# A one-layer encoder block on eight cores: both gates ahead of the sums over x, half of the attention's probabilities turned later, weight slabs loaded by four into a ring of 32

## The chip, the cores and the metric

The kernel runs on the 8 NeuronCores of one Trainium2 chip. Each core computes 64 of the 512 tokens, end to end, and no core waits for another. All matrices are float32. The metric is the device time of the slowest core, in microseconds, as a median of runs.

## The reference

For x of 512 x 1024, with weights in float32:

```python
h = rms_norm(x, mix_norm)
aq, ak, av, rq, rk, rv, rg, gate_a, gate_r = split(h @ w_in)      # 512,128,128,512,512,512,512,1024,1024
attn_out = gqa_attention(rope(rms_norm(aq)), rope(rms_norm(ak)), av) @ w_attn_o   # 8 heads of 64, 2 key heads
ry = bidirectional_retention(rope(rq), rope(rk), rv, decay)       # 4 heads of 128
ret_out = (group_norm(ry) * ret_norm_gain * silu(rg)) @ w_ret_o
x = x + (sigmoid(gate_a) * attn_out + sigmoid(gate_r) * ret_out) @ w_out
x = x + square(relu(rms_norm(x, mlp_norm) @ w_up)) @ w_down       # 1024 -> 4096 -> 1024
x = x + sigmoid(rms_norm(x, ple_norm) @ w_ple_gate) * (p @ w_ple)
return rms_norm(x, final_norm)
```

## The kernel before

**The weights.** Every weight that a core needs is streamed from HBM once, as 128 slabs of 128 x 1024 float32 (512 KB each), into a ring in SBUF (`raw_slabs`) of `RING` = 34 slots. The slabs lie in HBM in the order of use: keys and values (2), queries (8), retention keys (4), retention gate (4), first output gate GA (8), second output gate GR (8), retention values RV (4), attention output AO (4), embedding PLE (2), retention output RO (4), output projection (8), then up and down projections of the MLP (64), and the last gate PG (8). The HBM tensor is laid out by `GROUP` = 2 slabs, so that one DMA of `group_load` (L241) moves 1 MB in rows of 8 KB per partition. All loads are issued by SyncE (SP) in order. From slab 34 on, a load first waits until `s_used`, the count of slabs that TensorE is done with, is at least s - RING + GROUP = s - 32 (L243). The first slabs (`first_load`) and the last ones (L262, L267) are loaded singly, the very last in two halves.

**TensorE's order is written out by hand.** `own_slab` (L293) multiplies the core's 64 tokens by one slab: two matmuls of 512 columns, one for each half of the output channels, side by side in the array; on the chip each float32 matmul is two instructions, so a slab is four rows of L297. Around the change the order is: retention gate (L425), the turns (transposes) of probabilities 2 and 3 (`turn_probs`), `ret_scores(3)`, GA slabs 0 to 3, attention values PV (L447), GA slabs 4 to 7, `sums_over_x(0)`, GR 0 to 3, `sums_over_x(1)`, GR 4 to 7, RV (L476), AO (L490), PLE (L492), the turn of the normed retention output `y_n` (L495), RO (L500). `sums_over_x(a)` multiplies x by the retention probabilities `rp_t` of two of the four heads, so 64 instructions of 128 columns each time; VectorE scales each finished bank by the norm's gain into `z_t` (L999), and the RV slabs then multiply `z_t`.

**VectorE and ScalarE** follow by semaphores. After RV, VectorE makes the group norm of the retention output (L1004 to L1020) and sets `s_ry`. ScalarE copies turned probabilities out of PSUM (L667), takes the sigmoids of the gates (L682, L684) and copies `o_t` and `ry_t` (L680, L686).

**The end.** After the last down slab (S_DN3 + 7 = slab 119) VectorE adds the residual (L1065), TensorE turns it, VectorE scales it (L1044), and the last gate runs in three column groups, `PG_GROUPS` (L574 to L594): the first uses slabs 120 to 123, the second 124 and 125, the third 126 and 127. For each group ScalarE takes the sigmoid (L711), VectorE adds (L1077, L1079), ScalarE squares and sums (L716). TensorE adds up the sums (L547), VectorE makes the reciprocal root (`rsqrt_of_sum`, L765 to L782), both engines scale half of the output each, and two DMAs store it.

## Time and profile before

| | us |
|---|---|
| Median of 2 runs (224.38 to 225.23) | 224.81 |
| The profiled execution's own time | 225.64 |
| Its span, slowest core (core 1) | 224.0 |
| Spans of the eight cores | 220.4 to 224.0 |
| TensorE busy in the span | 196.1 (88%) |
| VectorE, ScalarE busy | 65.6, 37.8 |
| HBM read by the core | 69.40 MB |

The profile is one execution. What the table calls busy for TensorE includes matmuls whose ends are modelled, so 88% is not 88% of its peak. The span is 1.6 us short of the execution's own time, which is 0.8 us above the median.

### The profile page before, as it was taken

How to read it: one execution, taken by the hardware profiler on the slowest of the kernel's cores; microseconds unless marked ns; L12 is line 12 of the kernel's file. 1: busy time of each engine (PE TensorE's matmuls, PEld its weight loads, DVE VectorE, ACT ScalarE, POOL GpSimd, SP SyncE). 2: the span in 40 equal slices, each digit the busy share in tenths (PEclk: the TensorE clock that was granted, in tenths of full speed). 3: DMA queues.
4: the chain of work that ended last, by engine and by line, in shares of the span. 5: the costliest groups of instructions: out<-in, count | busy, mean ns of one | idle time of the engine just before them, and what ended most of it. 6: DMA issues, size and time to landing. Idle time of an engine off the chain costs nothing.

```text
span 224.0 us, 3029 instructions; the slowest of 8 cores (220.4 to 224.0 us)
## 1 busy us (share of the span) xinstructions
PE 196.1 (88%) x1052; PEld 104.0 (46%) x1052; DVE 65.6 (29%) x211; ACT 37.8 (17%) x75; POOL 0.9 (0%) x8
## 2 busy tenths in 40 slices
PE   7599999999999999999996879999999576466870
PEld 7476963444546746878722323333333122121570
DVE  0320768887888230202071320000000000001353
ACT  0443019031036611000101010211020010000141
POOL 1000000000000000000000000000000000000000
PEclk9979999999999999999999999999999999999995
DMA  4899999999999999999999999999999999999601
GB/s 114 200 385 312 332 351 332 342 338 350 328 344 339 353 326 341 329 316 339 344 316 355 336 350 334 348 338 348 336 345 338 354 331 309 339 331 351 240 13 47
DMA packets 10866, 69.85 MB, mean 312 GB/s; under 512 B 1346, under 2 KB 1762, under 8 KB 2916
## 3 DMA queue, kind: packets, MB, share of 16 engines
q1 hardware_dynamic: 10512, 69.50, 92.1%
q10 hardware_dynamic: 340, 0.17, 0.3%
q8 instruction: 9, 0.15, 0.2%
q14 instruction: 5, 0.04, 0.1%
HBM read 69.40 MB, written 0.26 MB: 311 GB/s over the span
## 4 chain that ended last, share of the span: by engine, by line
PE 61%; DMA 19%; SPq 13%; DVE 2%; issue 2%; ACT 1%; DVEq 0%; ACTq 0%
PE bank L297 23%; DMA raw_slabs<-in_slabs 19%; SPq L244 13%; PE bank L364 12%; PE bank L326 7%; PE bank L463 7%; PE bank L302 3%; PE bank L586 2%; PE bank L431 2%; PE bank L485 2%; PE bank L373 2%; PE bank L407 1%; PE bank L450 1%; PE bank L340 0%; DVE x_gained L1034 0%
## 5 line engine op out<-in xcount | busy, mean ns | idle before, releaser
L297 PE MATMUL bank<-raw_slabs,x_gained 128*64 128x512 f32 x256 | 57.6, 596 | 3.0 <-DMA raw_slabs<-in_slabs 2.5
L297 PE MATMUL bank<-raw_slabs,x_all 128*64 128x512 f32 x128 | 30.0, 598 | 9.0 <-DMA raw_slabs<-in_slabs 9.0
L297 PEld LDWEIGHTS bank<-raw_slabs,x_gained 128*64 128x64 f32 x256 | 18.3, 137 | 35.6 <-issue 35.1
L364 PE MATMUL bank<-x_gained,raw_slabs 128*128 128x512 f32 x64 | 28.3, 595 | 0.0
L297 PEld LDWEIGHTS bank<-raw_slabs,x_all 128*64 128x64 f32 x128 | 9.0, 136 | 27.6 <-issue 27.6
L1065 DVE SCALAR_TENSOR_TENSOR x_gained<-bank,small,x_own 128x256 f32<-128x256 f32 x2 | 0.9, 480 | 67.9 <-PE bank L297 67.9
L364 PEld LDWEIGHTS bank<-x_gained,raw_slabs 128*128 128x128 f32 x64 | 11.8, 190 | 15.0 <-issue 15.0
L326 PE MATMUL bank<-raw_slabs,x_gained 128*128 128x256 f32 x64 | 15.8, 404 | 2.9 <-DMA raw_slabs<-in_slabs 2.5
L463 PEld LDWEIGHTS bank<-work_b,x_all 128*128 128x128 f32 x128 | 14.4, 192 | 1.6 <-issue 1.6
L326 PEld LDWEIGHTS bank<-raw_slabs,x_gained 128*128 128x128 f32 x64 | 12.4, 199 | 5.8 <-issue 4.1
L463 PE MATMUL bank<-work_b,x_all 128*128 128x128 f32 x128 | 14.8, 277 | 0.0
L999 DVE TENSOR_TENSOR work_a<-bank,parameters_a 128x512 f32<-128x512 f32 x4 | 2.8, 692 | 22.6 <-PE bank L463 22.6
L792 DVE TENSOR_TENSOR x_gained<-bank,parameters_a 128x512 f32<-128x512 f32 x8 | 5.2, 686 | 13.8 <-PE bank L302 13.8
L699 ACT ACTIVATE work_b<-bank 128x512 f32<-128x512 f32 x4 | 2.4, 598 | 38.8 <-PE bank L297 38.8
L586 PE MATMUL bank<-raw_slabs,x_gained 128*64 128x128 f32 (+1 forms) x96 | 7.6, 310 | 0.9 <-DMA raw_slabs<-in_slabs 0.5
L297 PE MATMUL bank<-raw_slabs,attn_keys_values 128*64 128x512 f32 x32 | 7.3, 594 | 0.7 <-ACT attn_keys_values L686 0.7
L586 PEld LDWEIGHTS bank<-raw_slabs,x_gained 128*64 128x64 f32 x96 | 6.0, 137 | 2.1 <-issue 1.5
L308 PE MATMUL bank<-attn_keys_turned 128*128 128x128 f32 x20 | 4.6, 428 | 1.5 <-DVE attn_keys_turned L784 1.5
L302 PEld LDWEIGHTS bank<-made_on_chip,work_b 128*128 128x128 f32 x36 | 3.9, 142 | 4.2 <-issue 4.2
L302 PE MATMUL bank<-made_on_chip,work_b 128*128 128x128 f32 x36 | 5.4, 280 | 0.0
L302 PE MATMUL bank<-made_on_chip,x_all 128*128 128x128 f32 x32 | 5.4, 332 | 0.0
L302 PEld LDWEIGHTS bank<-made_on_chip,x_all 128*128 128x128 f32 x32 | 5.1, 181 | 0.4 <-issue 0.2
(157 smaller groups left out, 147.2 us busy)
## 6 DMA issues: line engine op xcount, KB each, us to landing
raw_slabs<-in_slabs SPq DMA_DIRECT2D x62, 1024.0 KB, 26.7
x_all<-in_x_all SPq DMA_DIRECT2D x4, 512.0 KB, 10.9
raw_slabs<-in_slabs SPq DMA_DIRECT2D x3, 512.0 KB, 11.2
raw_slabs<-in_slabs SPq DMA_DIRECT2D x2, 256.0 KB, 28.4
parameters_b<-in_par_b SPq DMA_DIRECT2D x1, 154.0 KB, 12.7
out_x<-x_own SPq DMA_DIRECT2D x1, 128.0 KB, 1.9
out_x<-x_own ACTq DMA_DIRECT2D x1, 128.0 KB, 2.1
key_angles<-in_par_k ACTq DMA_DIRECT2D x1, 18.0 KB, 9.5
```

The costliest lines, as they stand in the source:

```text
L244: sp.dma_start(raw[:, s % RING:s % RING + GROUP, :], slabs[s // GROUP].rearrange("p (a n) -> p a n", a=GROUP)).then_inc(s_slab[s % RING // ...
L297: m = pe.matmul(ps[bank][hh * TOK:(hh + 1) * TOK, :], lhs, raw[:, s % RING, hh * C:(hh + 1) * C], start=first, stop=last)
L302: return pe.transpose(ps[bank][:, at:at + P], src, ident)
L308: pe.matmul(ps[3][:, 0:P], warm_in, warm_in, start=True, stop=True)
L326: m = pe.matmul(ps[4 + t // 2][:, t % 2 * 256:t % 2 * 256 + 256], xg[:, k, t * P:(t + 1) * P], raw[:, S_AKV + j, kk * 256:(kk + 1) * 256], ...
L364: m = pe.matmul(ps[2 + h % 2][:, :], raw[:, s % RING, k * P:(k + 1) * P], xg[:, k, :], start=k == 0, stop=k == KD - 1)
L373: m = pe.matmul(ps[h // 2][:, at:at + TOK], rk_t[:, h % 2, t * P:(t + 1) * P], q_t[:, 256 + h * TOK:256 + (h + 1) * TOK], start=True, stop ...
L431: m = pe.matmul(ps[2][hh * TOK:(hh + 1) * TOK, 0:256], own_h(2 * j + kk), raw[:, s % RING, c0:c0 + 256], start=j == 0 and kk == 0, stop=j ...
L463: m = pe.matmul(bank[:, k % 4 * P:(k % 4 + 1) * P], x_tok[:, t, k * P:(k + 1) * P], rp_t[:, t, a * P:(a + 1) * P], start=t == 0, stop=t == ...
L485: m = pe.matmul(ps[4][hh * TOK:(hh + 1) * TOK, a * P:(a + 1) * P], z_t[:, k, h * TOK:(h + 1) * TOK], raw[:, s % RING, c0:c0 + RHD], start= ...
L586: m = pe.matmul(ps[bank][hh * TOK:(hh + 1) * TOK, 0:width], turned[:, n // 2, n % 2, :], raw[:, s % RING, c0:c0 + width], start=n == 0, st ...
L792: dve.tensor_tensor(xg[:, 4 * b:4 * b + 4, t * P:(t + 1) * P], by_block(ps[2 * (t % 2) + b]), by_column(b), ALU.mult).then_inc(s_xg, 1)
```

## The change

GROUP goes from 2 to 4 and RING from 34 to 32: `group_load` moves four slabs (2 MB, rows of 16 KB), its semaphore rises when all four have landed, and it waits for `s_used` of at least s - 28. Slabs 2 and 3 are loaded singly at the start, slabs 124 to 126 singly at the end. On TensorE, GA and GR run whole before the sums over x; the sums over x are one pass of 256 columns (all four heads) over four banks of two blocks each; each RV slab waits for its own bank of z (`s_z`, j + 1). The turns of probabilities 2 and 3 go behind RV, into banks 7 and 0; PLE is moved ahead of AO (in HBM too), PV behind PLE into bank 3, the turn of `y_n` ahead of AO. ScalarE takes the first gate's sigmoid ahead of its copies of probabilities 2 and 3, and the second gate's ahead of the copy of `o_t`. `y` and `y_n` move to another room. At the end the last group's sum of squares is made by VectorE with an accumulating SCALAR_TENSOR_TENSOR in place of ScalarE's, and three TENSOR_SCALAR of `rsqrt_of_sum` become SCALAR_TENSOR_TENSOR.

The diff, cut to its core:

```diff
-RING = 34
-
-GROUP = 2
+RING = 32
+
+GROUP = 4
...
-S_AO = S_RV + 4
-S_PLE = S_AO + 4
-S_RO = S_PLE + 2
+S_PLE = S_RV + 4
+S_AO = S_PLE + 2
+S_RO = S_AO + 4
...
-Z_BANKS = ((5, 6), (7, 0))
+Z_BANKS = (5, 6, 7, 0)
+
+P_BANKS = (4, 5, 7, 0)
...
+        y, y_n = (room_a[:, n * 256:(n + 1) * 256] for n in range(2))
...
-            group_load(2)
+            first_load(2)
+            first_load(3)
...
-            turn_probs(2)
-            turn_probs(3)
...
-            gate_slabs(S_GA, 3, (0, 1, 2, 3))
-
-
-            pe.wait_ge(s_pte, 4)
-            for t in range(NT):
-                for v in range(KV):
-                    m = pe.matmul(ps[4][v * HD:(v + 1) * HD, 0:2 * P], akv[:, t, P + v * HD:P + (v + 1) * HD],
-                                  p_t[:, t, v, :, :], start=t == 0, stop=t == NT - 1)
-            m.then_inc(s_pv, 1)
-
-            gate_slabs(S_GA, 3, (4, 5, 6, 7))
-
-            def sums_over_x(a):
-
-                pe.wait_ge(s_rp, 2 * a + 2)
-                for b in range(2):
...
-                            m = pe.matmul(bank[:, k % 4 * P:(k % 4 + 1) * P], x_tok[:, t, k * P:(k + 1) * P],
-                                          rp_t[:, t, a * P:(a + 1) * P], start=t == 0, stop=t == NT - 1)
-                    m.then_inc(s_zm, 1)
-
-            sums_over_x(0)
+            gate_slabs(S_GA, 3, range(KD))
...
-            gate_slabs(S_GR, 2, (0, 1, 2, 3))
-            sums_over_x(1)
-            gate_slabs(S_GR, 2, (4, 5, 6, 7))
-
-
-            pe.wait_ge(s_z, 4)
-            pe.wait_ge(s_ote, 1)
+            gate_slabs(S_GR, 2, range(KD))
+
+
+            pe.wait_ge(s_rp, RH)
+            pe.wait_ge(s_pte, 2)
+            for b, bank in enumerate(Z_BANKS):
+                for k in (2 * b, 2 * b + 1):
+                    for t in range(NT):
+                        m = pe.matmul(ps[bank][:, k % 2 * 256:k % 2 * 256 + 256], x_tok[:, t, k * P:(k + 1) * P],
+                                      rp_t[:, t, :], start=t == 0, stop=t == NT - 1)
+                m.then_inc(s_zm, 1)
+
...
+                pe.wait_ge(s_z, j + 1)
...
+            turn_probs(2)
+            turn_probs(3)
+            for k in range(2):
+                own_slab(S_PLE + k, 6, p_own[:, k, :], k == 0, k == 1)
+
+
+            pe.wait_ge(s_pte, 4)
+            pe.wait_ge(s_gate, 1)
+            for t in range(NT):
+                for v in range(KV):
+                    m = pe.matmul(ps[3][v * HD:(v + 1) * HD, 0:2 * P], akv[:, t, P + v * HD:P + (v + 1) * HD],
+                                  p_t[:, t, v, :, :], start=t == 0, stop=t == NT - 1)
+            m.then_inc(s_pv, 1)
+
+            pe.wait_ge(s_ry, 1)
+            for a in range(2):
+                m = turn(4, a * P, y_n[:, a * P:(a + 1) * P])
+            m.then_inc(s_ryt, 1)
+
+            pe.wait_ge(s_ote, 1)
             for k in range(4):
                 own_slab(S_AO + k, 1, o_t[:, k * TOK:(k + 1) * TOK], k == 0, k == 3)
-            for k in range(2):
-                own_slab(S_PLE + k, 6, p_own[:, k, :], k == 0, k == 1)
-
-            pe.wait_ge(s_ry, 1)
-            for a in range(2):
-                m = turn(7, a * P, y_n[:, a * P:(a + 1) * P])
-            m.then_inc(s_ryt, 1)
...
+            act.wait_ge(s_used, S_GA + 8)
+            act.activation(s_ga, ps[3][:, :], ACT.Sigmoid, scale=r_own).then_inc(s_gate, 1)
...
-            act.wait_ge(s_pv, 1)
-            act.copy(o_t, ps[4][:, 0:256]).then_inc(s_ote, 1)
-            act.wait_ge(s_used, S_GA + 8)
-            act.activation(s_ga, ps[3][:, :], ACT.Sigmoid, scale=r_own).then_inc(s_gate, 1)
             act.wait_ge(s_used, S_GR + 8)
             act.activation(s_gr, ps[2][:, :], ACT.Sigmoid, scale=r_own).then_inc(s_gate, 1)
+
+            act.wait_ge(s_pv, 1)
+            act.copy(o_t, ps[3][:, 0:256]).then_inc(s_ote, 1)
             act.wait_ge(s_ryt, 1)
-            act.copy(ry_t, ps[7][:, 0:256]).then_inc(s_ryte, 1)
+            act.copy(ry_t, ps[4][:, 0:256]).then_inc(s_ryte, 1)
...
-            final_square_sum(2)
...
-                step(dve.tensor_scalar(h, total, y_, y_, ALU.mult, ALU.mult))
+                step(dve.scalar_tensor_tensor(h, total, y_, y_, ALU.mult, ALU.mult))
...
-                step(dve.tensor_scalar(c_, a_, h2, b_, ALU.mult, ALU.add))
-                settle()
-                return dve.tensor_scalar(dst, c_, u, y_s, ALU.mult, ALU.add)
+                step(dve.scalar_tensor_tensor(c_, a_, h2, b_, ALU.mult, ALU.add))
+                settle()
+                return dve.scalar_tensor_tensor(dst, c_, u, y_s, ALU.mult, ALU.add)
...
-                    dve.wait_ge(s_pt, 4)
+                    dve.wait_ge(s_pt, 2)
...
-            for a in range(2):
-                for b in range(2):
-                    dve.wait_ge(s_zm, 2 * a + b + 1)
-                    dve.tensor_tensor(z_t[:, 4 * b:4 * b + 4, a * P:(a + 1) * P], by_block(ps[Z_BANKS[a][b]]), by_column(b),
-                                      ALU.mult).then_inc(s_z, 1)
+            for b, bank in enumerate(Z_BANKS):
+                dve.wait_ge(s_zm, b + 1)
+                dve.tensor_tensor(z_t[:, 2 * b:2 * b + 2, :], ps[bank][:, :].rearrange("p (k n) -> p k n", k=2),
+                                  mix_g[:, 2 * b:2 * b + 2].unsqueeze(2).to_broadcast([P, 2, 256]), ALU.mult).then_inc(s_z, 1)
...
+                if g == 2:
+
+                    dve.scalar_tensor_tensor(x_sq[:, part], xt[:, part], 1.0, xt[:, part], ALU.mult, ALU.mult,
+                                             accum_out=ss[:, S_FIN + 2:S_FIN + 3]).then_inc(s_ss4, 1)
...
-            dve.wait_ge(s_ss3, 1)
+            dve.wait_ge(s_ss4, 1)
...
-        rows(gr), several(rvw, 2), rows(w_attn_o), rows(w_ple), rows(w_ret_o),
+        rows(gr), several(rvw, 2), rows(w_ple), rows(w_attn_o), rows(w_ret_o),
```

## Rows read from the trace of the kernel before

**Rows 1.** Spans and granted clocks by core: slowest, fastest.

```profile
core 1: 224.0 us, clock 0.981
...
core 3: 220.4 us, clock 0.969
```

**Rows 2.** Page, part 2: TensorE clock, DMA share, GB/s, in 40 slices of 5.6 us.

```profile
PEclk9979999999999999999999999999999999999995
DMA  4899999999999999999999999999999999999601
GB/s 114 200 385 312 332 351 332 342 338 350 328 344 339 353 326 341 329 316 339 344 316 355 336 350 334 348 338 348 336 345 338 354 331 309 339 331 351 240 13 47
```

**Rows 3.** Windows of core 1: busy by engine, then clock, DMA share, GB/s.

```profile
10.00:15.00 5.00, 4.52 (x16) 3.62 (x16) 0.74 (x2) 1.22 (x3) 0.00 (x0) 0.66 1.03 387
...
105.00:110.00 5.00, 5.00 (x48) 2.72 (x47) 0.68 (x1) 0.69 (x1) 0.00 (x0) 1.00 1.01 347
```

**Rows 4.** Chain that ended last, in order of time: start us, us, what.

```profile
15.09 1.96 PE bank L326 x8
...
24.37 6.91 PE bank L326 x32
...
97.53 7.34 PE bank L463 x64
...
179.68 33.23 DMA raw_slabs<-in_slabs
```

**Rows 5.** Line L244 in the window 100 to 110 us: the issues, their time to landing.

```profile
L244 SPq DMA_DIRECT2D raw_slabs<-in_slabs x2: 328/328/328, 106.8 to 108.5; - x2
...
DMA to landing us min/median/max: 12.1/12.7/13.3
```

**Rows 6.** TensorE's timeline, core 1, from 170 us on: start us, us, what, idle before.

```profile
170.99 3.60 PE L297 MATMUL bank<-raw_slabs,x_gained 128*64 128x512 f32 x16
...
204.07 1.94 PE L297 MATMUL bank<-raw_slabs,x_all 128*64 128x512 f32 x8 [1.23 <-DMA raw_slabs<-in_slabs]
...
208.16 1.95 PE L586 MATMUL bank<-raw_slabs,x_gained 128*64 128x256 f32 x16 [0.39 <-DVE x_gained L1044]
...
210.60 1.95 PE L586 MATMUL bank<-raw_slabs,x_gained 128*64 128x256 f32 x16
...
213.04 3.71 PE L586 MATMUL bank<-raw_slabs,x_gained 128*64 128x128 f32 x64 [0.49 <-DMA raw_slabs<-in_slabs]
```

**Rows 7.** TensorE's timeline, core 4: last down pair, then slabs 122 and 124.

```profile
202.09 1.94 PE L297 MATMUL bank<-raw_slabs,x_all 128*64 128x512 f32 x8 [0.92 <-DMA raw_slabs<-in_slabs]
...
208.84 1.95 PE L586 MATMUL bank<-raw_slabs,x_gained 128*64 128x256 f32 x16 [0.17 <-DMA raw_slabs<-in_slabs]
...
211.30 3.71 PE L586 MATMUL bank<-raw_slabs,x_gained 128*64 128x128 f32 x64 [0.51 <-DMA raw_slabs<-in_slabs]
```

**Rows 8.** TensorE's timeline, core 1: RV, and the first RO slabs.

```profile
108.29 3.66 PE L485 MATMUL bank<-raw_slabs,work_a 128*64 128x128 f32 x64
...
118.31 3.65 PE L297 MATMUL bank<-raw_slabs,attn_keys_values 128*64 128x512 f32 x16 [0.72 <-ACT attn_keys_values L686]
```

**Rows 9.** VectorE's timeline, core 1: the group norm's last instruction.

```profile
116.61 0.43 DVE L1020 TENSOR_TENSOR work_c<-work_c,work_d 128x256 f32<-128x256 f32 x1
```

**Rows 10.** Timeline of all engines, core 1, from 218 us on.

```profile
218.11 0.31 ACT L716 ACTIVATE work_b<-x_own 128x128 f32<-128x128 f32 x1 [0.89 <-DVE x_own L1079]
218.12 0.29 DVE L1081 TENSOR_TENSOR work_b<-x_own,spread_rows 128x128 f32<-128x128 f32 x1
218.33 0.19 ACT L716 ACTIVATION_READ_ACCUMULATOR work_b<-x_own 128x1 f32 x1
...
219.39 0.28 DVE L772 TENSOR_SCALAR small<-bank,small 128x1 f32<-128x1 f32 x1
...
220.03 0.15 DVE L778 SCALAR_TENSOR_TENSOR small<-small 128x1 f32<-128x1 f32 x1
```

**Rows 11.** TensorE's timeline, core 1, at the start: the first wait for a slab.

```profile
10.20 3.09 PE L326 MATMUL bank<-raw_slabs,x_gained 128*128 128x256 f32 x8 [2.50 <-DMA raw_slabs<-in_slabs]
```

35 lines of the change are left out of this document (15 added, 20 removed).

## The prediction

> **What bounds the kernel now.** I read the spans by core first. The cores share no data, so each runs its own race, and they end between 220.4 and 224.0 us [rows 1]: 1.6% apart with the same program and the same number of bytes. The time is that of the last one.
>
> Then the page in 40 slices. From the third slice to the thirty-seventh the 16 DMA engines are busy over 90% of the time, and move 309 to 385 GB/s [rows 2]. In the windows of 5 us the share is 1.01 at 105 to 110 us, where TensorE is also fully busy [rows 3]. Two things look like the bound, and only one can be. The chain decides it if it is read with care: it runs along TensorE for the first 150 us, but it gets to the DMAs by "slot used, so load issued". Its last long piece is one load, issued at 179.68 us, that lands 33.23 us later [rows 4]. Over 30 us in a queue means that the issue was far from late. The worst place is around 107 us: the two loads issued there land 12.1 and 13.3 us after their issue [rows 5]. A pair is 1 MB, about 3.1 us of stream at 340 GB/s, so even there the queue held some 9 us of other loads, a part of it latency. The stream never starves. TensorE, with 3.60 us for four slabs [rows 6], is late only because the attention and retention work lies ahead: four slabs arrive in 6.2 us at that rate, or in 6.75 on core 4 (202.09 to 208.84 [rows 7]). Over the last 30 us it has caught up and waits for each pair, 1.23 us at 204.07 [rows 6].
>
> So the time is the start, 69.5 MB at the rate that HBM gives, then what must still be done behind the last slabs. Work of TensorE ahead of the catch-up costs nothing as long as the queue stays filled.
>
> **Part 1, the order of TensorE.** The sums over x go from 128 instructions of 128 columns to 64 of 256. Before, 64 take 7.34 us [rows 4], two such passes 14.7 us. For 256 columns the nearest row is 32 instructions in 6.91 us [rows 4], 0.216 each, so 64 take 13.8: 0.9 us less. RV starts without a wait: each slab takes 3.66 / 4 = 0.92 us [rows 8], and z of its bank was ready one pass earlier, except the fourth, which has 2.7 us for a VectorE operation of under 1 us. What was between RV and the turn of `y_n` was AO and PLE; RV ended at 111.95 us [rows 8] and `y_n` was ready at 116.61 + 0.43 = 117.04 [rows 9], 5.1 us later, just hidden. Now two turns (1.0 us), PLE (2 x 0.9) and PV (1.7) lie there, 4.5 us: a new wait of 0.6 us. In return RO does not wait any more for ScalarE's copy of `ry_t` behind the turn: 0.72 us of idle [rows 8] plus about 0.2 around it now lie behind AO. The sum is about -1.1 us for TensorE by the output projection. Its price on the time is nothing in either direction, since the DMA stream covers it: TensorE waits for slabs in the last stretch, and reaching it 1 us earlier adds 1 us of waiting. If that cover were gone, it would be worth the 1.1 us. ScalarE has the copies of probabilities 2 and 3 now behind RV; they lie under PLE.
>
> **Part 2, the ring.** The slots in use just ahead of an issue fall from 32 to 28: four slabs, 6.2 us of queue. The two gates ahead of the sums give some of that back, because `s_used` now stands at 34, not 30, when the sums begin. By hand: GA starts 1.0 us earlier (76.8), 16 slabs take 14.4, the sums end at 105.0, the second RV slab is done at 106.8. Then slab 64 is issued, at the very time at which it is issued now [rows 5]. Behind it lands slab 63, which by the cadence of 1.55 us comes at about 116.4, so the queue still holds over 9 us when the issue comes. Slabs 68 and 72 follow at 111 and 118 us, with 11 us. I cost the ring at nothing; the cover is those 9 us. If it is smaller by all of what a landing takes behind its last byte (a few us at most), it still does not reach zero.
>
> **Part 3, the rate of the stream.** No row shows a row of 16 KB. The nearest are the slices: about 340 GB/s with rows of 8 KB throughout, 309 to 356 from slice to slice [rows 2], with a full queue. What a larger DMA saves per transfer is already covered by other transfers in the queue. A gain or a loss can come only from how HBM takes longer rows. I take zero, as the engines are full already, and as bounds the spread of the cores under one program, 1.6% [rows 1] or 3.4 us either way.
>
> The Trainium skill speaks for a gain here: DMA: Bandwidth & Descriptors, section Anatomy of one DMA, gives each transfer about 2 us fixed plus its bytes at 436 GB/s (fitted there for the GpSimd path). By that, as an estimate, 1 MB takes 4.4 us and 2 MB 6.8, so that a larger group saves 1 us per MB. The trace disagrees, since with a full queue 1 MB already comes every 3.1 us. HBM Reference, section Specifications, of the Trainium skill gives each of two cores of a pair about 358 GB/s, some 5% over what the slices show, which would be all that is left to gain.
>
> **Part 4, the end.** This is where I find a cost. Let T be the landing of slab 119. Now slabs 116 and 117 are done by then, and only the pair 118, 119 is multiplied behind T: 1.94 us [rows 6]. After the change 116 to 119 land together, and all four are multiplied behind T: 3.60 + 0.1 = 3.7 us. So the input of the last gate is ready not 208.16 - 204.07 = 4.09 us behind T but 5.85. That alone would be hidden, as the slabs of the last gate come in later; but slabs 120 to 123 now land together too, at T + 6.8 (208.84 - 202.09 on core 4 [rows 7]), and even the first slab of the group can't be used ahead of that. From there the first column group takes 210.60 - 208.16 = 2.44 us to its second half and 1.95 more [rows 6]: it ends at T + 11.2. Slabs 124 and 125 landed by T + 9.2 (211.30 - 202.09 [rows 7]) and 127 by about T + 12.3, so nothing waits any more, and the 64 instructions of the other two groups, 3.71 us [rows 6], end at T + 14.9. Before they ended at T + 9.2 + 3.71 = T + 12.9 on core 4, and at 213.04 + 3.71 - 204.07 = T + 12.7 on core 1. Plus 2.0 us by core 4; if 120 to 123 land at T + 6.2 (the mean rate), plus 1.6. I take **+1.8 us**.
>
> The tail behind it gets shorter. ScalarE's square ran from 218.11 to 218.52, reading of the accumulator included [rows 10]. VectorE's takes its place; a 128 x 128 operation takes 0.29 [rows 10], so 0.1 less, or nothing if reading its accumulator costs what ScalarE's does. The three instructions of `rsqrt_of_sum` go from 0.28 to 0.15 [rows 10], 0.12 each: 0.36. The sum is **-0.45 us** (-0.3 at least). The other call of `rsqrt_of_sum` lies beside TensorE's last gate and is hidden, with some 0.2 us to spare.
>
> **The sum.** 225.64 + 1.8 - 0.45 = 227.0 for an execution like the profiled one; that one lies 0.83 above the median, so the same +1.35 on 224.81 gives **226.2 us**. From the terms of the end alone, own range 225.5 to 227.0.
>
> **The rivals.** (a) *The stream gains by longer rows.* For it speaks that every slab passes through it; against it that the queue is full already. To come out over 2% faster, under 220.3, the stream has to give 226.2 - 220.3 = 5.9 us of 204, 2.9%, so some 350 GB/s in place of 340. Single slices reach 350 and more, but always with lower ones beside them [rows 2]. At that point the time is 220.3; a gain of 1% gives 224.2. The fixed cost per transfer, above, would be a reason of this kind.
>
> (b) *The stream loses by longer rows,* or the thinner queue lets an engine run dry at 107 us. At the bound of 1.6%, 3.4 us, the time is 229.6, over 2% slower (229.3).
>
> (c) *TensorE's clock falls in the longer waits.* Groups of four make the idle time ahead of each burst 6.2 - 3.6 = 2.6 us instead of 1.23 [rows 6]. The start of this very trace shows what follows such a pause: 2.50 us of idle [rows 11], then a mean clock of 0.66 for 5 us [rows 3], which is the lower of its two levels, 1.2 GHz, most of the time, and 8 instructions take 3.09 us [rows 11] that take 1.96 at 2.4 GHz [rows 4]. Against it: before that pause TensorE had done turns and little else, here it comes from dense bursts, and with 1.2 us of idle the clock stays at full speed [rows 2]. If it hits the burst of 116 to 119, that takes some 2 us more, the last gate starts at T + 7.85, not 6.8, and the time is 227.2. If all the work behind T ran at 1.2 GHz, it would be 5 us more, 231. It decides for "slower" from 3.1 us over my forecast on, that is, when more than 6 us of TensorE's time behind T is at the low clock. The Trainium skill, TensorE: Matmul & The Clock Gate, section HAM oscillation — how this bites in real kernels, tells of a kernel whose array went to the low clock in the wait for each next slice; by that rule (c) would be the forecast, and the trace agrees for the pause at the start alone.
>
> (d) *The change of group at the end costs nothing,* if slabs of one group land so closely that the first ones don't matter: excluded by the semaphore, unless 120 to 123 land early. Then the time is 224.4, the shorter tail alone.
>
> **Chances.** The forecast 0.47; (d) and a small gain of the stream together 0.13, about 224.3; (a) over 2% faster 0.12; (c) 0.18, of which 0.05 slower than 2%; (b) 0.10, of which 0.08. So faster 0.12, same 0.75, slower 0.13; 2% is about what a measurement of this kernel can tell from no change. The range leaves out the far ends of (a) and of (b) and (c): 221.8 to 229.8.
>
> **What would show it.** After the change, TensorE's waits for DMAs in the last 50 us should come in fours, some 2.6 us ahead of 16 instructions of L297, at clock 1.00. The sums over x should be one piece of 13.8 us. The DMA share should stay near 1.0 between 100 and 125 us, and the slices near 340 GB/s; the last long stretch of the last gate should end about 15 us behind the landing of slab 119. The prediction is wrong if the slices move by more than 1.6%, if a DMA share under 0.95 shows near 107 us, or if the clock's row dips before 215 us.

## The result, and the profile after

The changed kernel takes **227.34 us** (median of 24 executions, 225.79 to 230.39), the kernel before 225.59 beside it (23 executions, 224.20 to 228.41). The ratio is 1.008, 95% interval 1.0057 to 1.0104: 1.8 us slower, less than 2%, so "same" by the measure of the forecast. Predicted were 226.2 against 224.81, a ratio of 1.006. In some executions neighbouring cores are granted a lower clock and the time is some per cent longer; the ratios leave those slow executions out.

The spans by core, of the profiled execution (225.79 us as a whole):

```profile
core 1: 223.6 us, clock 0.973
core 2: 223.0 us, clock 0.977
...
core 5: 224.2 us, clock 0.954
core 6: 224.1 us, clock 0.973
```

Before, the slowest was at 224.0 and the fastest at 220.4 [rows 1]; now the fastest is core 0 at 222.4, 1.8 us below the slowest. The slowest core is also the one with the lowest clock, which is the first hint. Part 2 of the page, core 5, TensorE clock, DMA share and GB/s in 40 slices of 5.6 us:

```profile
PEclk9889999999999999999999999999999799799596
DMA  6899999999999999999999999999999999999101
GB/s 147 223 322 401 321 343 330 354 342 342 346 336 346 345 336 345 342 359 321 339 351 333 338 342 342 345 362 333 351 324 345 340 359 336 333 332 335 66 0 47
```

The stream is as full as before and hardly faster: 320 to 360 GB/s, as in [rows 2]. The mean over 60 to 180 us and all cores is 341 GB/s against 339, and over 180 to 200 us, where TensorE waits for slabs, 342 against 332. But the clock's row has dips that [rows 2] does not have: a 7 in slices 32 and 35, and a 5 in slice 38, the last gate (the first slices are low in both). The windows of core 5 (busy time by engine, then granted clock, DMA share, GB/s) show both:

```profile
105.00:110.00 5.00, 5.00 (x64) 3.78 (x61) 1.80 (x9) 1.66 (x3) 0.00 (x0) 1.00 0.99 328
110.00:115.00 5.00, 4.39 (x31) 1.96 (x28) 1.91 (x9) 1.23 (x3) 0.00 (x0) 1.00 1.01 354
...
205.00:210.00 5.00, 4.21 (x24) 2.78 (x25) 0.87 (x3) 0.53 (x2) 0.00 (x0) 0.70 0.59 219
210.00:215.00 5.00, 5.00 (x44) 3.48 (x44) 1.94 (x11) 0.47 (x1) 0.00 (x0) 0.62 0.02 9
```

At 105 to 110 us the share is 0.99 (1.01 in [rows 3]). The one issue of that stretch, four slabs at 105.9 us, lands 13.7 us later, where the pairs of [rows 5] took 12.1 and 13.3. Four slabs are 6.2 us of stream at the rate of before, so some 7.5 us of it was the queue ahead of them (an estimate); on the other cores the issues of this stretch land 12.8 to 18.3 us later. The group loads' line in the window 100 to 110 us:

```profile
DMA to landing us min/median/max: 13.7/13.7/13.7
```

The first half on TensorE's timeline, core 5 (start us, us, line, operation, idle before):

```profile
89.81 14.08 PE L456 MATMUL bank<-work_b,x_all 128*128 128x256 f32 x64
103.83 3.71 PE L471 MATMUL bank<-raw_slabs,work_a 128*64 128x128 f32 x64
...
110.26 1.90 PE L486 MATMUL bank<-work_c,attn_keys_values 128*64 128x256 f32 x16
112.77 0.41 PE L306 MATMUL bank<-made_on_chip,work_a 128*128 128x128 f32 x2 [0.61 <-DVE work_a L1016]
113.11 7.09 PE L301 MATMUL bank<-raw_slabs,attn_keys_values 128*64 128x512 f32 x32
```

The sums over x are one piece of 14.08 us, the new wait for `y_n` is 0.61 us, and RO starts without the 0.72 us wait of [rows 8].

The end, core 0, which ran it at full clock. L301 is the down projection (L297 in [rows 6]), L584 the last gate (L586):

```profile
201.60 3.65 PE L301 MATMUL bank<-raw_slabs,x_all 128*64 128x512 f32 x16 [2.21 <-DMA raw_slabs<-in_slabs]
...
207.45 1.95 PE L584 MATMUL bank<-raw_slabs,x_gained 128*64 128x256 f32 x16 [0.45 <-DMA raw_slabs<-in_slabs]
...
209.87 5.44 PE L584 MATMUL bank<-raw_slabs,x_gained 128*64 128x256 f32 x80
```

Call T again the moment at which TensorE resumes with slab 119. Behind it lie four slabs, 3.65 us, not a pair's 1.94; the last gate starts at T + 5.85 and ends at 209.87 + 5.44 = 215.31, T + 13.7. The same view of core 1:

```profile
195.09 3.65 PE L301 MATMUL bank<-raw_slabs,x_all 128*64 128x512 f32 x16 [2.37 <-DMA raw_slabs<-in_slabs]
201.20 5.35 PE L301 MATMUL bank<-raw_slabs,x_all 128*64 128x512 f32 x16 [2.46 <-DMA raw_slabs<-in_slabs]
...
208.69 1.95 PE L584 MATMUL bank<-raw_slabs,x_gained 128*64 128x256 f32 x16 [0.39 <-DVE x_gained L1040]
...
211.11 5.44 PE L584 MATMUL bank<-raw_slabs,x_gained 128*64 128x256 f32 x80
```

Two waits of nearly one length, 2.37 and 2.46 us. Behind the first the sixteen instructions take 3.65 us, behind the second 5.35, and the window 200 to 205 us of this core has a granted clock of 0.66, the lower level (1.2 GHz) most of the time. So the last gate starts at T + 7.5 and ends at 216.55, T + 15.35. Core 5 has the best T of all and still ends last:

```profile
199.86 3.65 PE L301 MATMUL bank<-raw_slabs,x_all 128*64 128x512 f32 x16 [0.88 <-DMA raw_slabs<-in_slabs]
...
206.06 2.82 PE L584 MATMUL bank<-raw_slabs,x_gained 128*64 128x256 f32 x16 [0.79 <-DMA raw_slabs<-in_slabs]
...
209.76 7.42 PE L584 MATMUL bank<-raw_slabs,x_gained 128*64 128x256 f32 x80
```

Here the clock falls around the last gate: 2.82 + 7.42 us for what takes core 0 1.95 + 5.44, 2.85 us more, and nothing behind it to hide them. That gate waited for slabs 120 to 123, the last long piece of this core's chain of waits (start us, us):

```profile
166.04 39.88 DMA raw_slabs<-in_slabs
```

They landed at 205.92, T + 6.1. The three slowest cores (5, 6 and 1, at 224.2, 224.1 and 223.6) are just the three whose clock had fallen at T or later; the slowest of the other five is at 223.0. So in this execution the falls account for some 1.2 us of the end, if nothing else had held these cores back.

Means over the eight cores, before and after: T 201.5 and 201.3 us, span minus T 20.5 and 21.9. The stream brings slab 119 when it did before, and what comes behind it takes 1.4 us longer. This can be split. From T to the end of the last gate it was 13.2 us in the mean of the eight cores before (12.7 to 13.8). Now it is 14.0 on the five cores at full clock, 0.8 more, and 15.35, 15.35 and 17.3 on the three whose clock fell, which makes the mean 14.7. So about half of the lengthening in this execution is there at full clock, and half comes with the falls.

### The profile page after: what moved, and what is told of

Same layout as the page of the kernel before. It is cut to its first block, busy times and chain, and to the rows that moved or that the text cites. A ratio compares the mean times of both kernels' runs of the same rounds, so it can differ in the third digit from the quotient of the medians.

```text
span 224.2 us, 2856 instructions; the slowest of 8 cores (222.4 to 224.2 us)
## 1 busy us (share of the span) xinstructions
PE 199.9 (89%) x988; PEld 103.5 (46%) x988; DVE 65.5 (29%) x213; ACT 37.2 (17%) x73; POOL 0.9 (0%) x8
## 4 chain that ended last, share of the span: by engine, by line
PE 69%; DMA 21%; DVE 5%; issue 2%; ACT 1%; DVEq 0%; SPq 0%; ACTq 0%
PE bank L301 30%; DMA raw_slabs<-in_slabs 21%; PE bank L368 12%; PE bank L330 7%; PE bank L456 6%; PE bank L306 3%; PE bank L584 3%; PE bank L471 2%; PE bank L377 2%; PE bank L435 2%; PE bank L411 1%; PE bank L545 1%; ACT attn_keys_turned L709 0%; PE bank L344 0%; DVE work_b L1073 0%
## 5 line engine op out<-in xcount | busy, mean ns | idle before, releaser
L301 PE MATMUL bank<-raw_slabs,x_gained 128*64 128x512 f32 x256 | 58.6, 609 | 2.9 <-DMA raw_slabs<-in_slabs 2.4
L301 PEld LDWEIGHTS bank<-raw_slabs,x_gained 128*64 128x64 f32 x256 | 19.2, 140 | 37.8 <-issue 37.7
L301 PE MATMUL bank<-raw_slabs,x_all 128*64 128x512 f32 x128 | 30.7, 620 | 6.0 <-DMA raw_slabs<-in_slabs 6.0
L301 PEld LDWEIGHTS bank<-raw_slabs,x_all 128*64 128x64 f32 x128 | 9.6, 143 | 24.7 <-issue 24.7
L330 PE MATMUL bank<-raw_slabs,x_gained 128*128 128x256 f32 x64 | 16.4, 414 | 2.8 <-DMA raw_slabs<-in_slabs 2.3
L330 PEld LDWEIGHTS bank<-raw_slabs,x_gained 128*128 128x128 f32 x64 | 12.9, 207 | 5.8 <-issue 3.9
L456 PE MATMUL bank<-work_b,x_all 128*128 128x256 f32 x64 | 14.1, 381 | 0.0
L456 PEld LDWEIGHTS bank<-work_b,x_all 128*128 128x128 f32 x64 | 12.1, 190 | 2.4 <-issue 0.8
L584 PE MATMUL bank<-raw_slabs,x_gained 128*64 128x128 f32 (+1 forms) x96 | 10.2, 381 | 0.8 <-DMA raw_slabs<-in_slabs 0.8
L584 PEld LDWEIGHTS bank<-raw_slabs,x_gained 128*64 128x64 f32 x96 | 7.2, 164 | 3.0 <-issue 2.5
L301 PE MATMUL bank<-raw_slabs,attn_keys_values 128*64 128x512 f32 x32 | 7.1, 595 | 0.0
L664 ACT COPY work_c<-bank 128x512 f32<-128x512 f32 x4 | 2.1, 589 | 27.0 <-PE bank L306 24.4
L612 ACT ACTIVATE work_b<-x_all 128x1024 f32<-128x1024 f32 x4 | 4.2, 1058 | 6.6 <-DMA x_all<-in_x_all 6.5
## 6 DMA issues: line engine op xcount, KB each, us to landing
raw_slabs<-in_slabs SPq DMA_DIRECT2D x7, 512.0 KB, 14.8
```

Source lines behind the costliest of these rows:

```text
L301: m = pe.matmul(ps[bank][hh * TOK:(hh + 1) * TOK, :], lhs, raw[:, s % RING, hh * C:(hh + 1) * C], start=first, stop=last)
L330: m = pe.matmul(ps[4 + t // 2][:, t % 2 * 256:t % 2 * 256 + 256], xg[:, k, t * P:(t + 1) * P], raw[:, S_AKV + j, kk * 256:(kk + 1) * 256], ...
L456: m = pe.matmul(ps[bank][:, k % 2 * 256:k % 2 * 256 + 256], x_tok[:, t, k * P:(k + 1) * P], rp_t[:, t, :], start=t == 0, stop=t == NT - 1)
L584: m = pe.matmul(ps[bank][hh * TOK:(hh + 1) * TOK, 0:width], turned[:, n // 2, n % 2, :], raw[:, s % RING, c0:c0 + width], start=n == 0, st ...
L612: act.activation(sq[:, t % 2, :], x_tok[:, t, :], ACT.Square, accum_out=x_ss[:, t:t + 1]).then_inc(s_sq, 1)
```

## The experiments

They ran on three chips: e1 to e4 on one, e5 to e8 on a second, e9 to e12 on a third. Each ratio is against the kernel before on the same chip, with its 95% interval. The changed kernel itself (e5) ran on the second chip only, so where e1 to e4 or e9 to e12 are set beside it, differences of half a per cent mean nothing.

| label | what it is | ratio | interval |
|---|---|---|---|
| e9 | the kernel before, as if it were a change | 0.998 | 0.9945 to 1.0011 |
| e5 | the changed kernel again | 1.014 | 1.0096 to 1.0184 |
| e2 | new order and tail alone | 0.999 | 0.9956 to 1.0033 |
| e1 | groups of four alone | 1.018 | 1.0138 to 1.0225 |
| e12 | kernel before, ring of 30 | 1.008 | 1.0050 to 1.0115 |
| e6 | changed, last slabs by pairs from 100 | 1.002 | 0.9989 to 1.0056 |
| e7 | changed, pairs from 116 | 1.002 | 0.9991 to 1.0051 |
| e10 | changed, pairs 120 to 123 alone | 1.006 | 1.0018 to 1.0106 |
| e11 | changed, pairs 116 to 119 alone | 1.021 | 1.0167 to 1.0246 |
| e3 | changed, single slabs from 100 | 1.011 | 1.0068 to 1.0146 |
| e4 | changed, seven matmuls in each wait | 1.017 | 1.0096 to 1.0240 |
| e8 | changed, three matmuls in each wait | 1.016 | 1.0133 to 1.0185 |

**What a comparison of this kind can tell: e9 and e5.** The kernel before was run against itself, and the changed kernel on a second chip.

> The kernel before itself, as this run's yardstick and for its profile on the same chip: 1.000 within 0.3%, clock 1.00 from 20 to 215 us.

> The changed kernel itself, as the yardstick of the three that go with it: 1.008 to before, 1.0057 to 1.0104 as measured. If the loss hangs on the chip, as the runs of the last chip let one think (there groups of four in the old order gave 1.018), up to 1.015.

The null comparison holds 1.000. The changed kernel gave 1.014 where it had given 1.008: slower both times, but the two intervals just touch, so its size depends on the chip or the hour by half a per cent. Core 0 of this execution has the end as it was forecast (TensorE's timeline):

```profile
202.54 3.65 PE L301 MATMUL bank<-raw_slabs,x_all 128*64 128x512 f32 x16 [2.39 <-DMA raw_slabs<-in_slabs]
...
209.61 1.95 PE L584 MATMUL bank<-raw_slabs,x_gained 128*64 128x256 f32 x16 [1.66 <-DMA raw_slabs<-in_slabs]
...
212.02 5.44 PE L584 MATMUL bank<-raw_slabs,x_gained 128*64 128x256 f32 x80
```

Slabs 120 to 123 land at T + 7.1 (forecast 6.8) and the gate ends at 217.46, T + 14.9 (forecast 14.9). It is the latest of the six cores that ran the end at full clock; they end at T + 13.9 to 14.9, mean 14.4.

**Which part it is: e2 and e1.** The change falls into its order and tail, and its groups of four with their ring.

```diff
 e2, against the changed kernel
-RING = 32
+RING = 34
-GROUP = 4
+GROUP = 2
-            first_load(2)
-            first_load(3)
+            group_load(2)
```

> The changed kernel with GROUP 2 and RING 34 as before: the new order of TensorE and the shorter tail alone. Theory (order hidden under the stream, tail 0.45 us shorter, less the accumulator's reading): ratio to before 0.998, and no clock under 1.00 in the last 50 us. Rival (the new order costs the time): 1.008 or more.

> The kernel before with GROUP 4 and RING 32 alone (slabs 2 and 3 and 124 to 126 loaded singly, as that asks for); TensorE's order, the banks and the tail are those of before. Theory (the loss is made at the end, by the group of four and by the clock that falls in the longer waits): all of the loss and none of the shorter tail, so about 0.2% to 0.3% over the changed kernel, a ratio to before of 1.010 to 1.012; bursts of 16 instructions of L297 with waits of 2 to 3 us ahead of them from 170 us on, some of them over 5 us long. Rival (the new order starves the ring or delays TensorE): 1.000, as the order is that of before.

e1 is the same edit the other way round, made in the kernel before. The order and the tail are worth nothing that can be measured (0.999), as expected: TensorE's gain lies beside the stream. (No clock under 1.00 in the last 50 us was expected too; core 0 has 0.66 from 195 to 200 us.) The groups carry the loss: alone they gave 1.018, more than the 1.010 to 1.012 expected. I had put the loss all at the end. The windows of e1, core 0, show a second place:

```profile
105.00:110.00 5.00, 5.00 (x32) 2.70 (x32) 0.69 (x1) 0.00 (x0) 0.00 (x0) 1.00 0.38 154
110.00:115.00 5.00, 5.00 (x74) 4.04 (x72) 0.97 (x3) 0.69 (x1) 0.00 (x0) 1.00 0.88 295
```

In the old order the DMA engines run dry: a share of 0.38 and 154 GB/s, where the five microseconds before had 0.97 and 338. While TensorE does its sums no slab is used up, so no slot is freed and nothing is issued; with 28 slots in use ahead of an issue the queue empties before the sums end. The changed kernel has the second gate ahead of the sums, which frees four more slots in time, and the share stays at 0.99. So the order, worth nothing by itself, is what keeps the stream going with groups of four. How much time that saves was not measured on one chip: the interval of e1 overlaps that of e5.

**The lead alone: e12.** If that is so, a smaller ring must do the same to the kernel before, with its pairs untouched.

```diff
-RING = 34
+RING = 30
```

> The kernel before with RING 30 in place of 34 and nothing else: an issue waits for s - 28, as in the changed kernel, but in the old order of TensorE and by pairs. With groups of four the old order let the DMA share fall to 0.37 between 105 and 110 us. Theory (the new order is what pays for the smaller lead): the share falls here too, to 0.6 to 0.9 between 105 and 112 us, 0.5 to 2 us lost, ratio 1.002 to 1.009. Rival (it was the coarse issue of four slabs at a time and not the lead): share over 0.95, ratio 1.000.

The ratio is 1.008, inside the expected range; the stream dips deeper than expected, to shares of 0.47 and 0.58. Windows of core 0:

```profile
105.00:110.00 5.00, 5.00 (x37) 3.40 (x37) 0.69 (x1) 0.00 (x0) 0.00 (x0) 1.00 0.47 195
110.00:115.00 5.00, 5.00 (x72) 3.92 (x70) 0.12 (x1) 0.69 (x1) 0.00 (x0) 1.00 0.58 195
```

By the shares these two windows lack (0.53 + 0.42) x 5 = 4.8 us of stream on core 0, 2.7 in the mean of the eight cores, and the kernel loses 1.9 us. So part of it is won back later, and the trace does not show how. Pairs and the old end are untouched here, so 1.008 is the price of the lead. Together with the price of the end (1.2%, below) it would make 1.020, inside the interval of e1.

**The end by single slabs: e3.** The changed kernel, with slabs 100 to 126 loaded one by one. It should have cut the end shorter than ever.

```diff
+        FINE, WIDE = 100, 1
...
-            for s in range(4, SLABS - GROUP, GROUP):
+            for s in range(4, FINE, GROUP):
                 group_load(s)
-            for s in range(SLABS - GROUP, SLABS - 1):
-                sp.wait_ge(s_used, s - RING + 1)
+            for s in range(FINE, SLABS - 1, WIDE):
+                n = min(WIDE, SLABS - 1 - s)
+                sp.wait_ge(s_used, s - RING + n)
```

> The changed kernel with slabs 100 to 126 loaded singly, each with its own semaphore, out of the same layout in HBM (rows of 4 KB, 16 KB apart); all slabs ahead of 100 by four. Theory (the granularity at the end costs 1.8 us and the clock that falls in the waits 1 to 1.7): both gone, 2.8 to 3.5 us under the changed kernel, a ratio to before of 0.993 to 0.996. Rival 1 (only the clock matters): as the waits are short now, it gives the same, so this run does not tell it apart from the theory, the next one does. Rival 2 (the loss lies ahead of 170 us): unchanged, 1.008. If the stream's rate hangs on the length of the rows, the last 28 slabs lose up to 1% of 43 us, 0.4 us, of this.

Expected was a gain, measured 1.011. The end did get shorter: on core 0 slab 119 is used at 206.41 us and the last gate ends at 217.01 + 1.97 = 218.98, 12.6 behind it. But the gate starts at 211.3 us in the mean of the cores, where e2, on the same chip and with pairs, has 209.9: slab 119 came late. The windows of e3, core 0:

```profile
185.00:190.00 5.00, 3.93 (x16) 0.68 (x12) 0.00 (x0) 0.53 (x1) 0.00 (x0) 1.00 0.97 288
190.00:195.00 5.00, 2.17 (x9) 0.45 (x8) 0.00 (x0) 0.00 (x0) 0.00 (x0) 1.00 0.96 302
195.00:200.00 5.00, 3.24 (x12) 0.68 (x12) 0.00 (x0) 0.00 (x0) 0.00 (x0) 1.00 1.00 305
```

The engines are busy, and move 288 to 305 GB/s where core 0 of the changed kernel has 338 to 347 in the same windows. The mean of the eight cores over 180 to 200 us is 324, against 337 in e2 on the same chip. One slab out of a block of four is a row of 4 KB per partition, and the next partition's row begins 16 KB further on. The experiment changed three things, the grain, the length of a row and the size of a transfer (512 KB), and the lower rate that came with them took more than the grain gave. Which of row and size lowers the rate was not separated. (On cores 1, 3, 4 and 6 the clock was also low in the last bursts: twelve instructions in 4.35 to 4.49 us on three of them. How the 1.1% falls to the rate and to the clock stays open.)

**The end by pairs: e6 and e7.** Rows of 8 KB, as the kernel before has them, from slab 100 on and from slab 116 on. The edit is e3's with `FINE, WIDE = 100, 2` and `116, 2`.

> The changed kernel with slabs 100 to 125 loaded by pairs (rows of 8 KB out of the layout of four, 16 KB apart) and slab 126 singly, each pair with its own semaphore. Loading them singly lost 4% of the stream's rate in that stretch, about as much as the finer end gave. Theory: pairs lose 1% of rate at most (0.4 us), and win 1.8 us of granularity and the clock's 1 to 1.6 us: 2 to 3 us under the changed kernel, 0.995 to 0.999 to before. Rival (any finer load in the layout of four loses more than the granularity is worth): the same as the changed kernel or over it.

> As the last, but pairs only from slab 116 on: the waits of 2 to 3 us ahead of the groups 100 to 115 stay, and the clock may fall in them. Theory: the burst of 116 and 117 comes right behind that of 112 to 115, so there is no long wait and no low clock where it counts, and only 118 and 119 lie behind their landing: as good as pairs from 100 on, within 0.5 us. Rival (what the low clock costs ahead of slab 116 counts): 1 us or more over the kernel with pairs from 100.

Both give 1.002 where the changed kernel gives 1.014 on the same chip: the loss is gone (e6 was expected at 0.995 to 0.999, so a little better than it is). The rate stays: over 180 to 200 us the mean of the eight cores is 342 GB/s in e6 and 341 in e5 (core 0: 339 in e6, 341 in the profile after, 317 in e3). Its end on TensorE's timeline, core 5:

```profile
203.28 1.94 PE L308 MATMUL bank<-raw_slabs,x_all 128*64 128x512 f32 x8 [1.93 <-DMA raw_slabs<-in_slabs]
...
207.37 1.95 PE L591 MATMUL bank<-raw_slabs,x_gained 128*64 128x256 f32 x16 [0.39 <-DVE x_gained L1047]
...
209.78 5.74 PE L591 MATMUL bank<-raw_slabs,x_gained 128*64 128x256 f32 x80
```

A pair behind T, the gate at T + 4.09 and its end at T + 12.2: the end of [rows 6] again, in a kernel that loads 100 slabs by four. The same chip has the changed kernel (e5), so the two can be set side by side: T is 202.8 us in the mean of the cores of e6 and 202.7 in e5, and from T to the end of the gate it takes 12.6 us in e6, 14.4 in e5 on the six cores at full clock, 14.8 on all eight. Here 1.7 of the 2.2 us are there at full clock. And e7, which does so only for the last eight slabs ahead of the single ones, is as good as e6. So what costs is the grain of eight slabs, not that of the other hundred, and no gain by the rate of the stream is left that this comparison could show.

**Which half of the eight: e10 and e11.** Pairs for 120 to 123 alone (what the last gate waits for), and for 116 to 119 alone (what is multiplied behind T).

```diff
+        FINE = range(120, 124)
...
             for s in range(4, SLABS - GROUP, GROUP):
-                group_load(s)
+                if s not in FINE:
+                    group_load(s)
+                    continue
+                for a in range(0, GROUP, 2):
+                    sp.wait_ge(s_used, s + a - RING + 2)
+                    sp.dma_start(raw[:, (s + a) % RING:(s + a) % RING + 2, :],
+                                 slabs[s // GROUP][:, a * SLAB:(a + 2) * SLAB].rearrange("p (a n) -> p a n", a=2))\
+                      .then_inc(s_fine[(s + a - FINE.start) // 2], 16)
```

In e11 the first line has `range(116, 120)`.

> The changed kernel, of which slabs 120 to 123 alone are loaded as two pairs, each with its own semaphore; 116 to 119 stay one group of four. It takes away the second half of the loss at the end: the first column group of the last gate starts when its input is ready, 5.85 us behind the landing of slab 119, and not when slab 123 has landed, 6.8 us behind it or later, and so the pause ahead of it is shorter too. Theory: 1.0 us less by the wait and some tenths by the clock that does not fall there: 1.003 to 1.009 to before, between the changed kernel (1.014 on the last chip, 1.008 on the first) and the one with pairs from 116 on (1.002). Rival (only what lies behind slab 119 counts): no better than the changed kernel.

> The changed kernel, of which slabs 116 to 119 alone are loaded as two pairs; 120 to 123 stay one group of four. It takes away the first half: only slabs 118 and 119 are multiplied behind their landing, the input of the last gate is ready 4.1 us behind it. Theory: that alone is worth nothing, since the last gate still waits for slab 123 until 6.8 us behind it, now 1.8 us longer idle; with the clock falling in that wait in more cores it may even be slower: 1.008 to 1.018. Rival (the four slabs behind slab 119's landing are the loss): 1.000 to 1.004.

e10 gives 1.006, in its range. Its interval reaches from the 1.002 of both halves done to the 1.008 of the changed kernel, so by its time alone it is neither. Core 0, TensorE's timeline:

```profile
204.97 3.65 PE L312 MATMUL bank<-raw_slabs,x_all 128*64 128x512 f32 x16 [0.71 <-DMA raw_slabs<-in_slabs]
...
210.77 1.95 PE L595 MATMUL bank<-raw_slabs,x_gained 128*64 128x256 f32 x16 [0.39 <-DVE x_gained L1051]
...
213.19 5.44 PE L595 MATMUL bank<-raw_slabs,x_gained 128*64 128x256 f32 x80
```

No core waits for a DMA ahead of the last gate any more; it starts when its input is ready, at T + 5.80 (the prediction worked out 5.85), and all eight run it at full clock. On core 7, the slowest, the clock fell in the burst at T instead, 5.35 us, and the gate starts at T + 7.50. e11 was expected at 1.008 to 1.018 and gave 1.021, the largest ratio of all and clearly over e10 on the same chip. The input is ready early now, and the gate has the longer wait for slabs 120 to 123, 1.27 to 2.86 us. On five of eight cores the clock falls in it, as on core 4:

```profile
210.52 2.75 PE L595 MATMUL bank<-raw_slabs,x_gained 128*64 128x256 f32 x16 [2.16 <-DMA raw_slabs<-in_slabs]
...
214.15 7.49 PE L595 MATMUL bank<-raw_slabs,x_gained 128*64 128x256 f32 x80
```

The two halves do not add up. What counts is the wait right ahead of the last gate, because all that lies behind it, 7.4 us of TensorE at full clock, is on the path, and took 10.2 us on three of these five cores (2.75 + 7.49 on core 4).

**Filling the waits: e4 and e8.** If falls of the clock cost time, work in the waits should win it back. Seven (e4), and then three (e8, `range(3)`), matmuls of the identity with itself (into an unused bank) stand ahead of each group of 100 to 116.

```diff
+            def keep_busy():
+                for _ in range(7):
+                    pe.matmul(ps[2][:, 0:P], ident, ident, start=True, stop=True)
...
                 for n in ks:
+                    if (S_DN[f] + n) % 4 == 0 and f >= 2:
+                        keep_busy()
```

> The changed kernel with seven extra matmuls of 128 columns (identity by identity, into a bank that nobody reads, about 1.6 us) ahead of each of the five groups of slabs 100 to 119, where TensorE waits 2 to 3 us for the DMA: groups of four as they are, only the idle time is filled. Theory: the clock stays at 1.00 until 205 us, every burst takes 3.65 us and not 5.35, and the slowest core gains the part of the last burst's 1.7 us that is not hidden behind the landing of slab 123: 1 to 1.5 us under the changed kernel, ratio to before 1.002 to 1.004. Rival (the clock costs nothing, the last gate waits for its slabs anyway): 1.008, with the clock at 1.00 all the same.

> The changed kernel with three extra matmuls of 128 columns (0.7 us) ahead of each of the five groups of slabs 100 to 119, in place of seven (1.6 us), with which the clock of four cores went to 0.81 for the whole last stretch and the kernel lost. Theory (a shorter pause keeps the clock, and the load of seven was too much): clock at 1.00 in most cores until 205 us, 0.5 to 1.5 us under the changed kernel. Rival (the clock is not what costs, or any extra work brings 0.81): the same or more than the changed kernel.

Both missed. e4 gives 1.017. The windows of its core 7:

```profile
175.00:180.00 5.00, 4.68 (x28) 2.72 (x26) 0.00 (x0) 0.00 (x0) 0.00 (x0) 0.92 1.01 349
...
185.00:190.00 5.00, 5.00 (x24) 2.12 (x25) 0.00 (x0) 0.60 (x1) 0.00 (x0) 0.81 1.00 338
190.00:195.00 5.00, 5.00 (x26) 2.66 (x24) 0.00 (x0) 0.00 (x0) 0.00 (x0) 0.81 1.00 341
```

TensorE does not pause any more, and the clock is not at 1.00 but at a steady 0.81, neither of the two levels. It is so on cores 0, 1, 6 and 7 from about 180 to 210 us, which have spans of 229.3 to 231.7 us; the other four, at 1.00 in most of that stretch, have 223.6 to 226.9. The Trainium skill, TensorE: Matmul & The Clock Gate, section Seeing it yourself, describes a peak-current limiter that takes a die to 13/16 of the clock (0.81) when three of its cores run dense matmuls. The level agrees with these rows; that it takes the whole die does not, for here it held two cores of each. But the added matmuls are not shown to be the cause: in 8 of the 17 executions of the kernel before on this chip neighbouring cores have mean clocks of 0.80 to 0.93 as well, with no matmul added, and none of those executions was traced. So e4 says little beyond this, that its three executions in the ratio (230.4 to 233.3 us) show no gain.

e8, with less than half of that work and on another chip, has no stretch at a steady 0.81 and gives 1.016, no better than the changed kernel on its chip. Core 7, TensorE's timeline:

```profile
201.10 3.65 PE L301 MATMUL bank<-raw_slabs,x_all 128*64 128x512 f32 x16
...
207.90 3.02 PE L593 MATMUL bank<-raw_slabs,x_gained 128*64 128x256 f32 x16 [1.39 <-DMA raw_slabs<-in_slabs]
...
211.80 7.22 PE L593 MATMUL bank<-raw_slabs,x_gained 128*64 128x256 f32 x80
```

The burst behind T is at full speed on all eight cores (that of slabs 112 to 115 is not on four of them, behind waits of 1.8 to 2.4 us that were left). The clock falls one wait later, ahead of the last gate, where no matmul stood. Cores 0, 4 and 7, the three slowest (226.1 to 226.5), all show this. It wasn't tried to fill that wait too.

**The clock over many executions.** Spans and clocks of every core are there for all executions that the comparisons use, so the falls can be counted without a trace. On the second chip, with the third in the last three lines (a core's share counts as low under 0.965):

| kernel | executions | mean clock | low | mean span of a core |
|---|---|---|---|---|
| before | 23 | 0.984 | 0% | 221.9 us |
| changed (e5) | 5 | 0.972 | 17% | 223.8 |
| pairs from 100 (e6) | 11 | 0.978 | 5% | 222.3 |
| pairs from 116 (e7) | 9 | 0.973 | 14% | 221.9 |
| three matmuls (e8) | 5 | 0.973 | 28% | 224.3 |
| before, third chip | 17 | 0.981 | 0% | 225.0 |
| pairs 120 to 123 (e10) | 9 | 0.965 | 40% | 226.3 |
| pairs 116 to 119 (e11) | 4 | 0.959 | 75% | 227.7 |

The changed kernel's first 24 executions say the same: mean clock 0.971, 26% low. On the chip of e1 and e2 the kernel before has 5% low, e2 4% and e1 53%. So most falls come with groups of four. But e7 has nearly as many as e5 and costs nothing: in its trace the falls lie in the earlier groups, where TensorE has a wait to spare for them, and none in front of the last gate. e10 has more than twice as many (40%), and in its trace none ahead of the last gate either. A fall costs what lies behind it uncovered.

## Why the prediction was right, and where it was off

**The sign and the size** came out: +1.35 us predicted, +1.8 measured. The mechanism that was forecast, coarse last groups, is shown by e6 and e7. That the size fits is in part luck. In the profile after, the forecast mechanism gives 0.8 us at full clock where 1.8 was put, the shorter tail gives back 0.15 to 0.2 where 0.45 was put, and the clock, put at nothing in the sum and at a chance of 0.18, gives about as much as the groups. One of the signs by which the prediction said it would be wrong did appear: the clock's row dips before 215 us. The others did not in the middle of the kernel, where the mean rate moved by 0.7% and the share near 107 us is 0.99; from 180 to 200 us the rate is 2.8% up, more than the bound of 1.6%, in the mean of the cores.

**Part 1, the order.** The sums were put at 13.8 us and took 14.08; the wait for `y_n` at 0.6 and took 0.61; the wait ahead of RO went. All of it was costed at nothing, and e2 (0.999) bears that out.

**Part 2, the ring.** Costed at nothing by a queue of over 9 us in the new order. The trace after has a share of 0.99 and a landing 13.7 us behind the issue, of which the group itself takes 6.2. So the queue held some 7.5 us on this core, less than the 9 counted on, and still did not run dry. What "if that cover is gone" is worth, e12 showed: 0.8% for four slots in the old order. The prediction counted on the gates moved ahead of the sums for "some of that back"; in the traces it is all that was needed: 0.99 with them, 0.38 without (e1).

**Part 3, the rate.** Zero was taken, within 1.6%. In the middle it is 0.7% up and in the last 20 us ahead of T more, and T is nearly where it was (201.3 against 201.5 us); e6 and e7, which keep the long rows nearly throughout, do not beat the kernel before. The prediction had weighed the fixed part of each transfer (the Trainium skill, DMA: Bandwidth & Descriptors, section Anatomy of one DMA) against the full queue; the trace after sides with the queue.

**Part 4, the end.** The mechanism was right and is shown: pairs for eight slabs take the loss away (e7), and a core at full clock had the gate's end at T + 14.9 as worked out (e5), with the landing of 120 to 123 at T + 7.1. In the profile after, that landing came earlier on core 0, by T + 5.85, and the end at T + 13.7. So +1.8 was near on the chip of e5 and e6 (+1.7 at full clock) and too much by 1 us in the profile after (+0.8). Two choices did that. The 6.8 for the landing came from one core, where the five at full clock now start the gate at T + 5.8 to 6.8. And the old end was read from cores 1 and 4, T + 12.7 and 12.9, where the mean of the eight is 13.2.

**The tail** is mis-sized too. It was put at -0.45 us, 0.36 of that for three instructions of `rsqrt_of_sum` that go from 0.28 to 0.15. The end of core 5, VectorE's timeline:

```profile
218.56 0.29 DVE L1079 SCALAR_TENSOR_TENSOR work_b<-x_own 128x128 f32<-128x128 f32 x1
218.77 0.08 DVE L1079 DVE_READ_ACCUMULATOR work_b<-x_own 128x1 f32 x1
...
219.73 0.22 DVE L769 SCALAR_TENSOR_TENSOR small<-bank,small 128x1 f32<-128x1 f32 x1
...
220.31 0.15 DVE L775 SCALAR_TENSOR_TENSOR small<-small 128x1 f32<-128x1 f32 x1
220.57 0.22 DVE L777 SCALAR_TENSOR_TENSOR small<-small 128x1 f32<-128x1 f32 x1
```

The instruction that [rows 10] has at 0.15 takes its scalar from a constant and still does it in 0.15 (L775). The three new ones read theirs from a column in memory and take 0.22 (two of them shown), so they save 0.06 each and not 0.12. From the end of the last gate to the end of the span it was 7.2 to 7.5 us before, mean 7.30, and is 7.0 to 7.5 now, mean 7.16 (7.25 and 7.05 on core 1): 0.15 to 0.2 won, not 0.45.

**Rival (c), the clock,** happened beside the forecast mechanism and did not take its place. Its price was near: with the burst behind T at the low clock the gate should start at T + 7.85; cores 1 and 6 have T + 7.5. Its chance of 0.18 was too low. The argument against it was that with 1.2 us of idle the clock stays up, and that here the pause comes out of dense bursts. In the last three bursts ahead of the gate the clock fell at least once on seven of the eight cores, behind waits of 2.1 to 3.0 us. The Trainium skill's rule of the array that goes to the low clock while it waits for each next slice (TensorE: Matmul & The Clock Gate, section HAM oscillation — how this bites in real kernels) pointed this way, and the trace agrees in part: some of the waits, not each. The prediction priced all the work behind T at the low clock (5 us), but not the wait ahead of the last gate as a place of its own, where a fall costs 2.85 us on core 5 against 1.7 at T.

**Rivals (a), (b) and (d)** did not come: T did not move, the share near 107 us stays at 0.99, and the change of group at the end does not cost nothing.

**What stays open.** Why the changed kernel measures 1.008 on one chip and 1.014 on another. Which of two waits of the same length lets the clock fall. How much of the 1.8 us is the clock's over many executions: the traces give about half in one execution and a fifth in another, and no version that was run has groups of four at the end and a clock that stays up on all cores. What lowers the clock to 0.81 in e4, the added matmuls or what also happens to the kernel before on that chip, and why it came on four cores and not on a whole die. No version that was run beats the kernel before; the new order alone (0.999) and pairs at the end (1.002) equal it.

## What to carry to other kernels

In a kernel bound by a stream, keep the last transfers small, whatever the others are: a group costs what must be done behind its last byte, and here the last two groups of four (4 MB of 69.8) made the whole difference of 1.2% between e5 and e7. Judge the depth of a ring at the longest stretch in which the consumer frees no slot, in the order as it will be: the same four slots cost nothing in one order and 0.8% in the other. And give a wait of a few microseconds ahead of uncovered TensorE work the price of a fallen clock as well, but do not count on filling the waits with work that is for nothing: the two forms tried here gained nothing (1.017 and 1.016).

## What was not expected of the hardware

- Transfers of 512 KB in rows of 4 KB that lie 16 KB apart brought 324 GB/s in the mean of the eight cores over 180 to 200 us (e3), pairs in rows of 8 KB out of the same layout 342 (e6), and groups in rows of 16 KB 342 (the changed kernel), with a mean share of 0.99 to 1.01 on every core. A busy DMA engine is not a fast one.
- In e4 two cores of each die ran at a steady clock of 0.81 from about 180 to 210 us, while the other two stayed at 1.00; the cores at 0.81 ended up to 8 us behind. What brought it is open.
- The clock fell behind a wait of 2.46 us and held behind one of 2.37 on the same core; on core 5 it fell around a wait of 0.79 us that followed one of 0.95. The length of a single wait did not tell which.
- In e12 the stream lacked 2.7 us in the mean of the cores (4.8 on core 0), and the kernel lost 1.9 us.
